# A macaron decoder step on eight cores: token relayout inside SBUF, and side work moved between stages

### What is the reference?

```python
# swiglu(h, w_in, w_out): gt, up = split(h @ w_in); (silu(gt) * up) @ w_out
h = x * (1 + sc1) + sh1                       # sc, sh, gt: from silu(c) @ w_ada + b_ada
x = layer_norm(DN_ALPHA * x + FFN_RES * gt1 * swiglu(h, ffn1_w_in, ffn1_w_out), ln1_g, ln1_b)
h = x * (1 + sc2) + sh2
a, bg, u_pool, gate_a, gate_b = split(h @ w_in)          # hybrid_mixer
glu = a * sigmoid(bg)
conv, new_conv = causal_depthwise_conv(glu, conv_prev, conv_w, conv_b)      # width 31
y_a = silu(layer_norm(conv, conv_ln_g, conv_ln_b)) @ w_conv_out
pooled, new_pool = multiscale_pool(u_pool, pool_prev, pos0)                 # windows 2, 4, 8, 16
y_b = (einsum('btgi,gij->btgj', pooled, pool_w) * pool_scale) @ w_pool_out
m = (sigmoid(gate_a) * y_a + sigmoid(gate_b) * y_b) @ w_out
x = layer_norm(DN_ALPHA * x + gt2 * m, ln2_g, ln2_b)
h = x * (1 + sc3) + sh3
x = layer_norm(DN_ALPHA * x + FFN_RES * gt3 * swiglu(h, ffn2_w_in, ffn2_w_out), ln3_g, ln3_b)
```

### What was edited?

The GLU output and the normalised conv output are laid out anew by transfers within SBUF (four per chunk, 32 channels each) without the two DRAM tensors. Two Toeplitz buffers are added, in tiles that are idle then, and the first loads come earlier. The sums over the sample conv state, with their load, move from A's first FFN output to B's first FFN input; the pool state's load, the pooling weight's load, its scaling and the first folding load move to later blocks of that stage, and the folding steps go two by two, the first pair in the middle of a block. The last stage is cut into 512, 320 and 192 tokens instead of 512, 384 and 128, and its last part uses six PSUM banks in turn.

```diff
--- before.py
+++ after.py
@@ -29,7 +29,7 @@
 GHAL = 8
 UH = 6
 UR = UH + NM
-NTOEP = 5
+NTOEP = 7
 FO = 4352
 
 PV = {n: i for i, n in enumerate(
@@ -230,8 +230,6 @@
 
     xr_d = {(n, i): dscr("xr%d%s" % (i, n), [KC, 128, g.W], F32)
             for n, g in (("a", GA), ("b", GB)) for i in (1, 2)}
-    glu_dr = dscr("glu_dr", [KC, 128, NP], BF16)
-    sl_dr = dscr("sl_dr", [KC, 128, NP], BF16)
     wp_dr = dscr("wp_dr", [2, 128, SLOT], BF16)
     tp_dr = dscr("tp_dr", [NG, 128, 36 * 32], BF16)
 
@@ -287,8 +285,9 @@
         tst = VS[:, 0:7 * 1152].rearrange("p (s n) -> p s n", n=1152)
         conv = VB[:, 0:8192].rearrange("p (g n) -> p g n", n=NM)
         sqc = [scr[i // 2][:, (i % 2) * 512:(i % 2) * 512 + 512] for i in range(4)]
-        toep = XS[:, :, :].rearrange("p s n -> p (s n)").bitcast(BF16)[:, 0:NTOEP * 1152].rearrange(
-            "p (s n) -> p s n", n=1152)
+        xs_bf = XS[:, :, :].rearrange("p s n -> p (s n)").bitcast(BF16)
+        toep = [xs_bf[:, i * 1152:(i + 1) * 1152] for i in range(5)] + [
+            poolw[:, :, :, :].rearrange("p a b n -> p (a b n)")[:, 0:1152], cwv[:, :, :].rearrange("p g n -> p (g n)")]
 
         def chunk(base, g, c):
             return base[:, c * g.W:(c + 1) * g.W]
@@ -342,10 +341,12 @@
         def P3(ap, g):
             return ap.rearrange("p (t n) -> p t n", n=g.NB)
 
-        def mm(outs, lhs, rhs, nk, order=None):
+        def mm(outs, lhs, rhs, nk, order=None, mid=None):
             order = list(range(nk)) if order is None else list(order)
             for i, k in enumerate(order):
                 lt, rt = lhs(k), rhs(k)
+                if mid is not None and i == nk // 2:
+                    mid()
 
                 def fn(e, i=i, lt=lt, rt=rt):
                     ins = None
@@ -615,12 +616,12 @@
             while pend:
                 pend.pop(0)()
 
-        def ffn_out(g, f, gm, get, hook):
+        def ffn_out(g, f, gm, get, hook, mid=None):
             for oc in range(KC):
                 s = wblock(ffn_out_w[f][oc], FC * 128)
                 v = sl(s, FC, 128)
                 b = oc % 2
-                mm(bank(b, g), lambda k, v=v: v[:, k, :], lambda k: hid(g, k), FC)
+                mm(bank(b, g), lambda k, v=v: v[:, k, :], lambda k: hid(g, k), FC, mid=mid and (lambda: mid(oc)))
                 resid(g, pb(b, g), pbs(b), oc, gm, get(oc))
                 hook(oc)
 
@@ -715,13 +716,14 @@
                 return pool3[:, c * g.W:(c + 1) * g.W]
 
             mset(GP[:, :, 0:GHAL], 0.0) if first else cpy(GP[:, :, 0:GHAL], ghalo[:, :, :])
-            def glu_read(c):
-                dst = GP[:, 4 * c:4 * c + 4, GHAL:]
-                dma("sp", "gr%d" % (c % 2), [(dst, glu_dr[c].rearrange("(g c) (q m) -> (c q) g m", g=4, q=NQ))], [dk("glu_dr", c)], [dst])
+            def glu_move(c):
+                st = glst[:, c % 2, :]
+                pairs = [(GP[:, 4 * c + i, GHAL:], st[32 * i:32 * i + 32, :].rearrange("c (q m) -> c q m", q=NQ)) for i in range(4)]
+                dma("sp", "gr%d" % (c % 2), pairs, [st], [GP[:, 4 * c:4 * c + 4, GHAL:]])
 
             def tload(gi):
                 if gi < NG:
-                    o = toep[:, gi % NTOEP, :]
+                    o = toep[gi % NTOEP]
                     dma("sp", "tl%d" % (gi % NTOEP), [(o, tp_dr[gi])], [dk("tp_dr", gi)], [o])
 
             ws = {}
@@ -748,11 +750,9 @@
                     tt(P3(st, g), pb(1, g), P3(z, g), ALU.mult)
                     tt(ncp_sb[:, c, :, :], pb(1, g).rearrange("p t (q n) -> p (t q) n", n=NM)[:, :, NM - 8:NM],
                        z.rearrange("p (q n) -> p q n", n=NM)[:, :, NM - 8:NM], ALU.mult)
-                dma("sp", "gw%d" % (c % 2), [(glu_dr[c], st)], [st], [dk("glu_dr", c)])
-                if c > 0:
-                    glu_read(c - 1)
-                if 2 <= c < 2 + NTOEP:
-                    tload(c - 2)
+                glu_move(c)
+                if c < NTOEP:
+                    tload(c)
                 bg.step(1)
             bg.drain()
 
@@ -766,10 +766,10 @@
                     for t in range(2):
                         gi = 2 * u + t
                         for d in range(ND):
-                            ins = e.matmul(ps[:, bk, t * NM:(t + 1) * NM], toep[:, gi % NTOEP, d * 128:(d + 1) * 128],
+                            ins = e.matmul(ps[:, bk, t * NM:(t + 1) * NM], toep[gi % NTOEP][:, d * 128:(d + 1) * 128],
                                            GP[:, gi, GHAL - d:GHAL - d + NM], start=(d == 0), stop=(d == ND - 1))
                     return ins
-                S.add("pe", cmm, reads=[toep[:, (2 * u + t) % NTOEP, :] for t in range(2)] + [GP[:, 2 * u:2 * u + 2, :]],
+                S.add("pe", cmm, reads=[toep[(2 * u + t) % NTOEP] for t in range(2)] + [GP[:, 2 * u:2 * u + 2, :]],
                       writes=[ps[:, bk, :]])
                 tload(2 * u + NTOEP)
                 tload(2 * u + NTOEP + 1)
@@ -788,7 +788,6 @@
 
             ublk = {1: wblock(w_in[5]), 0: wblock(w_in[4])}
             gb_w = [wblock(w_in[8]), wblock(wp_dr[0], key=[wpk(0)])]
-            glu_read(KC - 1)
             if first:
                 for b in range(2):
                     mset(UPQ[:, 3 * b, :, 0:UH], 0.0)
@@ -865,10 +864,6 @@
                 finish_stats(ps[:, 6, 0:NM], ps[:, 6, NM:512], ms, rsd)
                 rstd_of(rsd, 0)
 
-            def sl_read(c):
-                d_ = siluln(c)[:, 0:NP]
-                dma("sp", "sr%d" % (c % 4), [(d_, sl_dr[c])], [dk("sl_dr", c)], [d_])
-
             def gen_convln():
                 conv_norm()
                 yield
@@ -886,11 +881,9 @@
                             act(slst[:, c % 4, gi % 4, :], conv[:, gi, :], AF.Silu, bias=cpv[:, 2, gi:gi + 1], scale=cpv[:, 1, gi:gi + 1])
                         if u % 2 == 1:
                             s_ = slst[:, c % 4]
-                            dma("sp", "sw%d" % (c % 4), [(sl_dr[c].rearrange("(g c) (q m) -> (c q) g m", g=4, q=NQ), s_)], [s_], [dk("sl_dr", c)])
-                            if c > 0:
-                                sl_read(c - 1)
+                            d_ = siluln(c)[:, 0:NP]
+                            dma("sp", "sw%d" % (c % 4), [(d_[32 * i:32 * i + 32, :].rearrange("c (q m) -> c q m", q=NQ), s_[:, i, :]) for i in range(4)], [s_], [d_])
                     yield
-                sl_read(KC - 1)
 
             bg.add(gen_convln())
 
@@ -962,7 +955,7 @@
                     resid(g, pb(b, g), pbs(b), oc, 5, get(oc))
 
         def tail(g, f, gm, src, name):
-            parts = ((0, 512), (512, 384), (896, 128))
+            parts = ((0, 512), (512, 320), (832, 192))
             rflat = ring[:, :, :].rearrange("p s n -> p (s n)")
             wsl = [VS[:, i * 2816:(i + 1) * 2816] for i in range(3)] + [rflat[:, i * 2816:(i + 1) * 2816] for i in range(5)]
             xsl = XS[:, :, :].rearrange("p s n -> p (s n)")
@@ -987,7 +980,7 @@
                 feed = feeds[part]
                 for oc in range(KC):
                     v = wsl[oc].rearrange("p (k n) -> p k n", n=128)
-                    bk = 3 * (oc % 2) + part
+                    bk = 3 * (oc % 2) + part if part < 2 else (2, 5, 0, 3, 1, 4)[oc % 6]
                     mm([(ps[:, bk, 0:rn], r0, rn)], lambda k, v=v: v[:, k, :], lambda k: hid(g, k), FC)
                     resid(g, ps[:, bk:bk + 1, 0:rn], None, oc, gm, feed.got[oc], r0, rn, sums=part < 2)
                     feed.load()
@@ -1029,31 +1022,34 @@
 
         ffn_in(GA, 0, hook_f1in_a)
         h0b = gen_h0b()
-        scv = sample_loads(sconvT, 480)
 
         def hook_f1out_a(oc):
             next(h0b, None)
             if oc == 0:
                 next(h0b, None)
-            sample_conv_state(scv, oc)
             if oc in (1, 4):
                 ada_block(12 + oc // 4)
 
         ffn_out(GA, 0, 2, lambda oc: chunk(VB, GA, oc), hook_f1out_a)
-        spl = sample_loads(spoolT, 240)
-        fold_loads()
+        scv = sample_loads(sconvT, 480)
+        spl = []
         bg.add(gen_ln(GA, "ln1_g", "ln1_b", 3, xr_d["a", 1], "xr1a"))
 
         def hook_f1in_b(j):
             bg.step(1)
+            if j < 8:
+                sample_conv_state(scv, j)
+            if j == 8:
+                spl.append(sample_loads(spoolT, 240))
+                fold_loads()
             if j in (4, 9, 14, 19):
                 ada_block(14 + (j - 4) // 5)
-            if j == 5:
+            if j == 12:
                 fold_scale()
-            if j == 7:
+            if 13 <= j < 21:
+                sample_pool_state(spl[0], j - 13)
+            if j == 21:
                 fold_weight(0)
-            if j >= 14:
-                sample_pool_state(spl, j - 14)
 
         ffn_in(GB, 0, hook_f1in_b)
         bg.drain()
@@ -1061,12 +1057,18 @@
         feed.fill()
 
         def hook_f1out_b(oc):
+            if oc == 2:
+                fold_weight(1)
+            if oc:
+                fold_step(2 * oc)
+                fold_step(2 * oc + 1)
+
+        def mid_f1out_b(oc):
```

(9 more changed lines are left out.)

### Where does the old version spend its time?

How to read it: one execution, slowest core, us unless ns; L and a number is a source line. 1 busy time by engine, 2 the same in 40 slices (tenths; PEclk the granted TensorE clock), 3 DMA queues, 4 the chain that set the end, 5 groups by cost and what they waited for, 6 DMA issues and landing times.

```text
span 1626.2 us, 24448 instructions; the slowest of 8 cores (1608.9 to 1626.2 us)
## 1 busy us (share of the span) xinstructions
PE 1494.4 (92%) x9258; PEld 858.0 (53%) x9258; DVE 689.8 (42%) x935; ACT 472.1 (29%) x688; POOL 133.9 (8%) x253
## 2 busy tenths in 40 slices
PE   0899996997999898999999798999999999999994
PEld 0566664543444365765664364444666665444453
DVE  1123314544222274863377476437441134441255
ACT  0111102243211173553126355312441111321124
POOL 2011110001110000000010000101000010000000
PEclk9999998998999999999999999999999999999997
DMA  9999998829939669638375963848477465565622
GB/s 190 165 148 198 200 194 184 175 67 178 195 63 197 121 139 262 168 99 189 65 150 126 240 168 112 196 76 178 95 168 150 63 124 109 118 164 85 115 63 94
DMA packets 98052, 235.41 MB, mean 145 GB/s; under 512 B 9824, under 2 KB 35168, under 8 KB 97760
## 3 DMA queue, kind: packets, MB, share of 16 engines
q0 software_dynamic: 37136, 124.11, 46.8%
q1 hardware_dynamic: 60800, 109.74, 21.7%
HBM read 308.03 MB, written 48.50 MB: 219 GB/s over the span
## 4 chain that ended last, share of the span: by engine, by line
PE 76%; DMA 15%; DVE 4%; issue 2%; ACT 2%; SPq 0%; DVEq 0%; POOL 0%; ACTq 0%; POOLq 0%
PE ps L353 71%; DMA glu_dr<-R 5%; PE ps L769 4%; DMA ring<-ffn_w_in 3%; DMA ring<-w_ada 2%; DMA XS<-tp_dr 1%; DMA VS<-sconvT 1%; DMA sl_dr<-R 1%; DVE VB L320 1%; DVE VB L323 1%; DMA tp_dr<-VS 1%; PE ps L417 1%; ACT L316 1%; DVE R L320 1%; ACT rstd_sb L316 0%
## 5 line engine op out<-in xcount | busy, mean ns | idle before, releaser
L353 PE MATMUL ps<-hA,ring 128*128 128x348 bf16 x3072 | 466.6, 312 | 8.5 <-DMA ring<-ffn_w_in 3.6
L353 PE MATMUL ps<-hB,ring 128*128 128x512 bf16 x2048 | 452.8, 381 | 20.2 <-DMA ring<-ffn_w_in 9.5
L353 PE MATMUL ps<-R,ring 128*128 128x348 bf16 (+3 forms) x2378 | 402.5, 330 | 16.9 <-DVE VB L323 16.9
L353 PEld LDWEIGHTS ps<-hA,ring 128*128 128x128 bf16 x3072 | 297.9, 97 | 170.3 <-issue 10.1
L353 PEld LDWEIGHTS ps<-hB,ring 128*128 128x128 bf16 x2048 | 200.2, 98 | 262.5 <-issue 29.3
L320 DVE TENSOR_TENSOR R<-ps,scr 128x1024 bf16<-128x1024 f32 (+2 forms) x112 | 128.8, 1156 | 468.3 <-PE ps L353 397.1
L353 PEld LDWEIGHTS ps<-R,ring 128*128 128x128 bf16 x2378 | 228.9, 98 | 185.0 <-issue 18.2
L316 ACT ACTIVATE scr<-ps 128x1044 f32<-128x1044 f32 (+1 forms) x136 | 140.1, 1030 | 636.0 <-PE ps L353 632.3
L316 ACT ACTIVATE scr<-VB 128x1044 f32<-128x1044 f32 (+3 forms) x56 | 51.9, 926 | 306.8 <-DVE VB L323 129.3
L323 DVE SCALAR_TENSOR_TENSOR VB<-ps,modT,XS 128x1024 f32<-128x1024 f32 (+4 forms) x56 | 55.0, 983 | 106.1 <-PE ps L353 97.1
L769 PE MATMUL ps<-VS,XS 128*128 128x256 bf16 x576 | 74.5, 293 | 16.2 <-DMA XS<-tp_dr 13.9
(11 more groups left out here) (117 smaller groups left out, 730.2 us busy)
## 6 DMA issues: line engine op xcount, KB each, us to landing
ring<-ffn_w_in POOLq DMA_DIRECT2D x88, 512.0 KB, 9.4
ring<-w_in POOLq DMA_DIRECT2D x40, 512.0 KB, 9.1
ring<-w_ada POOLq DMA_DIRECT2D x36, 512.0 KB, 17.5
XS<-tp_dr SPq DMA_DIRECT2D x64, 288.0 KB, 4.8
ring<-ffn_w_out POOLq DMA_DIRECT2D x48, 352.0 KB, 7.0
tp_dr<-VS SPq DMA_DIRECT2D x32, 288.0 KB, 16.1
XS<-x_b SPq DMA_DIRECT2D x16, 512.0 KB, 9.5
VB<-x_a SPq DMA_DIRECT2D x4, 1044.0 KB, 30.9
```

What stands on the lines that cost most here:

```text
L353: ins = e.matmul(o, lt, rt[:, c0:c0 + n], start=(i == 0), stop=(i == nk - 1))
```

### What were the times without the change?

| | before |
|---|---|
| median of 3 runs | 1625.28 us (1620.86 to 1633.52) |
| the profiled execution | 1627.72 us, span of its slowest core 1626.2 us |
| spans of the 8 cores | 1608.9 to 1626.2 us |
| granted clock of TensorE, by core | 0.979 to 0.986 |
| TensorE matmuls | 1494.4 us busy, 92% of the span |
| VectorE | 689.8 us, 42% |
| ScalarE | 472.1 us, 29% |
| GpSimd | 133.9 us, 8% |
| bytes moved by the core's DMA engines | 235.41 MB |

### Did it help?

New time over old: 0.9676, so faster.

The changed kernel takes 1572.56 us (median of four runs; 1571.22 to 1573.83 us in three and 1667.0 us in the fourth); the ratio to the kernel before is 0.9676, 95% interval 0.9617 to 0.9736.

The account below looks back on a forecast made before the run. With TensorE busy for 92% of the span, only its idle time and lower-clock stretches could be won: 15 + 9 - 3 + 5 + 14 + 2 = 42 us, so 1583 us, range 1562 to 1604 us.

Parts of the forecast that it names:

- The sconvT load in front of the residual: A's first FFN output: moving this load ends TensorE's 13.6 us residual wait; about 13 us, plus about 2 us for the clock.
- 2 us for the clock: A's first FFN output: about 2 us more, because the clock fell to a mean of 0.83 around the stall.
- The blocked weight queue: First FFN: ffn_w_in loads no longer queue behind the pooling weight's load, itself behind VectorE's scaling; about 9 of 9.5 us.
- The part given back: First FFN: sample sums join VectorE and spoolT lands during busy transfers; 3 us lost, an estimate.
- Folding two by two: Between output blocks: two fold steps instead of three need no third bank; 4.9 us, entered as 5 in the sum.
- The mixers: Two more buffers and a transfer queue freed of the DRAM round trip cut Toeplitz waits: 10 us, plus 4 us; 14 together.
- smaller waits: Mixers: 4 us, an estimate, for smaller waits and the clock behind them, beside 10 us for Toeplitz blocks.
- The tail: After 1600 us: a 192-token last part shifts VectorE norm work from the middle part but lengthens the final norm; 2 us.
- The feared way to a slower kernel: Mixers: 16 SBUF moves land late, each holding VectorE and TensorE some 3.5 us longer; mixers' 14 us lost too, 1650 us.

### Why was the prediction right, and which terms were mis-sized?

The forecast, 1583 us within 1562 to 1604, held the 1572.56 us measured, and its mechanism held: the change ends waits of TensorE in several separate stages. The sum was 42 us; the mean span of the 8 cores fell by 53.9 us, and the time of the slowest core by about 50 us. The terms were less good than the sum: one was 6 us too large, one 13 us too small, and these errors partly cancel.

The main cause is two things of nearly equal size. In the first FFN stages, side work no longer stands in front of the residual, the weight queue and the folding copies: 22.8 us of the 53.9 (with the side work alone put back these stages took 20.2 us longer). In the mixers, the GLU output no longer goes through DRAM (with the DRAM relayout alone put back the mixers took 19.4 us longer) and there are two more Toeplitz buffers (7.1 us longer with five); the mixers shrank by 26.7 us. The tail gave 4.1 us. For the whole kernel the parts do not simply add: undone one at a time, the side work cost 14.2 us of mean span, the relayout 19.9 and the two buffers 5.2, which with the tail makes 43.4 of the 53.9 us (by the time of the slowest core some 48 of 52 us). The rest belongs to no part that was undone by itself; the early first Toeplitz loads were never undone.

1. **The sconvT load in front of the residual: 15 us forecast, 9.2 us measured (mean).** In the profile TensorE waited 13.6 us for a residual on VectorE behind this load; the reading was right for the core that it came from: its stage of 95.5 us became 80.2 us. But on two of the eight cores the stage showed no such wait in the kernel before (80.0 us), since the load landed after 12.6 and 13.2 us on these two and after 19.3 to 25.1 us on the others. The second part of the term, 2 us for the clock, is seen in the kernel before: in the 13 us of the stall the granted clock fell to 0.61 and in the 4 us behind it was 0.57, near the lower of the two levels (1.2 of 2.4 GHz), though TensorE was busy for all of those 4 us.

```profile
247.00:260.00 13.00, 0.10 (x1) 0.13 (x2) 3.24 (x8) 0.53 (x1) 0.35 (x1) 0.61 1.01 224
260.00:264.00 4.00, 4.00 (x17) 2.13 (x17) 3.48 (x10) 2.52 (x3) 0.00 (x0) 0.57 0.52 154
264.00:270.00 6.00, 6.00 (x42) 3.94 (x41) 3.63 (x5) 3.72 (x4) 0.53 (x1) 1.00 0.65 175
```

   (Kernel before, core 0; busy us of TensorE, its weight loads, VectorE, ScalarE, GpSimd, then the granted clock, the DMA share and GB/s.) The Trainium skill's page "TensorE: Matmul & The Clock Gate", section "What's actually happening", says that a gate sets this clock by how busy TensorE has been; the rows agree.

2. **The blocked weight queue: 9 us forecast, less 3 us given back; 8.0 us measured.** The mechanism was shown apart: in the kernel before, with nothing else changed, putting that one load behind the stage's last weight load brought the stage from 167.6 to 157.3 us. The part given back, which the forecast put down to the sample sums and the load of the pool state, came on single cores and from another load: scaling on VectorE waited 10.4 us for the pooling weight on core 5 (queued behind the pool state, it took 40.6 us to land), TensorE 5.3 us for VectorE, and the stage took 164.9 us there and 157.6 us on most cores.

```profile
DVE poolw L326 <- DMA VS<-pool_w: 10.4, 1, 10.4
DVE R L319 <- DMA VS<-R: 9.7, 3, 5.1
```

   (Changed kernel, core 5: who waited for whom, total us, times, longest us.)

3. **Folding two by two: 5 us forecast, 5.6 us measured** (88.5 to 82.9 us); the waits for the folding copies are gone.

4. **The mixers: 14 us forecast, 26.7 us measured. This is the term that was mis-sized.** It rested on one core's waits for Toeplitz blocks, 13.9 us; over the 8 cores of the kernel before these waits were 7.7 to 25.1 us, 16.7 us on the mean. And it counted as "smaller waits", 4 us, what was a second loss by the GLU output's way through DRAM, in B's GLU stage, which shrank from 73.6 to 67.3 us. The forecast named the buffers and the relayout together; put back alone, the relayout is worth nearly three times the buffers (19.4 against 7.1 us in the mixers).

5. **The tail: 2 us forecast, 4.1 us measured** (89.5 to 85.4 us). It was not undone by itself; no other edit of the change lies in that stage, and it stayed within 85.3 to 86.2 us in all variants of the changed kernel. How the new cut and the six banks share it is open.

6. **The feared way to a slower kernel, moves that land as late as the DRAM hop's 17.18 us, did not happen, but is there in small.** VectorE still waits for a move (the second row above, 9.7 us on core 5), where it waited 13.7 us for the DRAM stores in the kernel before (mean of 8 cores 9.3 against 18.3 us). In A's GLU stage a move landed in 5.7 to 7.7 us (medians of the 8 cores), in B's in 9.3 to 10.8 us; there a store to DRAM had taken 11.6 to 13.6 us and the read back another 9.4 to 12.8 us. So in B a move lands only a little sooner than a store did, and what is gone is the second landing. The Trainium skill's page "DMA: Bandwidth & Descriptors", section "Why small descriptors are slow (HBM only)", says that transfers within SBUF do not pay the penalty for small pieces; the moves here are 512-byte runs in transfers of 64 KB, and no run set their size against another.

What stays open: how the 19.4 us that the relayout through DRAM costs divide. Adding the bytes of its stores to the changed kernel, with nobody waiting for them, cost at most 8.7 us in the mixers; with the relayout through DRAM and its GLU reads put a chunk later, so that no read held the queue, the kernel got back 6.1 us in the convolutions but nothing in the GLU stages, and 2 to 3 us of the span. So bytes and held queue both seem to count. VectorE's wait for stores to land, which no run took away by itself, may be the rest; the shares are not settled. Nor is it known why, with the side work back in its old stages, the mixers were 6.2 us shorter than in the changed kernel.

### What carries over to other kernels?

A transfer that waits for an engine, put in an in-order queue, stops everything behind it: look in the issuing queue for a long idle time that an engine ended, not only at the engine that starves later, and put such a transfer behind the loads that others need soon. Read a wait on every core before sizing it; here the same wait was 0 on two cores and 13.6 us on the profiled one. A relayout through DRAM can cost by its bytes, by its two landings and by the queue that waits between them; here a move within SBUF was worth more than deeper buffers for its neighbours. Undo the parts one at a time and compare the sum with the whole: here a gain in early stages was partly given back in later ones.

### What was not expected of the hardware?

The 8 cores run the same program, yet the wait behind one 1.9 MB load was 14 us on one core and none on another, in one execution, and waits for Toeplitz blocks ranged from 7.7 to 25.1 us. And undoing a gain in early stages shortened later ones: the convolutions took 58.9 and 58.2 us with the side work back, against 60.6 and 60.3 us. The waits for Toeplitz blocks go with the order in which neighbouring cores arrive. In the kernel before, of each pair (0 and 1, 2 and 3, 4 and 5, 6 and 7) the core that came into mixer A first waited 20.9 to 25.1 us for them and the other 7.7 to 13.9 us, and in all three other kernels with the GLU output through DRAM the first of each pair waited longer, too. What the two share is not shown by these runs; it means that the profiled core, a late one of its pair, showed less of this loss than the mean.
